# Issuing the retention projection's evacuation and RoPE inside the previous step's second half

**Profiler page.** How to read it: one execution, slowest core, us unless ns; L and a number is a source line. 1 busy time by engine, 2 the same in 40 slices (tenths; PEclk the granted TensorE clock), 3 DMA queues, 4 the chain that set the end, 5 groups by cost and what they waited for, 6 DMA issues and landing times.

```text
span 3135.5 us, 34336 instructions; the slowest of 8 cores (3072.8 to 3135.5 us)
## 1 busy us (share of the span) xinstructions
PE 1798.1 (57%) x9928; PEld 957.9 (31%) x9928; DVE 991.9 (32%) x3022; ACT 730.2 (23%) x1924; POOL 116.9 (4%) x354
## 2 busy tenths in 40 slices
PE   0145255276555676646677556567584667665665
PEld 0133233255333332313333223333132333232222
DVE  1233333244214432313432221443221443222322
ACT  2111221212123222212222221222221222211221
POOL 0000000000001100000110000110000010000000
PEclk9976676597779996769898688888697989777886
DMA  5999899844442222342222134222135223124443
GB/s 177 303 283 291 251 293 285 258 124 129 135 158 61 61 108 81 114 161 81 61 101 81 70 141 153 61 68 108 54 115 193 69 61 108 54 94 166 120 159 101
DMA packets 200023, 430.35 MB, mean 137 GB/s; under 512 B 6816, under 2 KB 159520, under 8 KB 173536
## 3 DMA queue, kind: packets, MB, share of 16 engines
q1 hardware_dynamic: 199840, 428.16, 43.0%
HBM read 364.04 MB, written 64.09 MB: 137 GB/s over the span
## 4 chain that ended last, share of the span: by engine, by line
PE 38%; DMA 23%; ACT 13%; DVE 13%; issue 9%; SPq 2%; DVEq 1%; ACTq 0%
PE PJ L515 23%; DMA x<-w_u 10%; PE PJ L814 5%; DMA ub<-scr_w 4%; DMA y_main<-x 2%; DMA sgg<-x_main 2%; DMA x<-x_pre 2%; SPq L272 2%; PE PJ L750 2%; ACT os L597 2%; DVE r L485 2%; ACT pexp L770 1%; ACT junk L600 1%; ACT os L557 1%; ACT vd L538 1%
## 5 line engine op out<-in xcount | busy, mean ns | idle before, releaser
L515 PE MATMUL PJ<-ub,hT 128*128 128x256 bf16 (+4 forms) x6080 | 1208.5, 358 | 249.0 <-DMA ub<-scr_w 248.8
L515 PEld LDWEIGHTS PJ<-ub,hT 128*128 128x128 bf16 (+1 forms) x6080 | 632.3, 107 | 671.1 <-issue 351.8
L485 DVE TENSOR_TENSOR r<-PJ,ropeB 128x128 f32<-128x128 f32 (+2 forms) x272 | 97.9, 360 | 607.8 <-ACT vd L538 357.4
L814 PE MATMUL PJ<-ub,mixT 128*128 128x512 bf16 (+1 forms) x1152 | 261.0, 388 | 1.4 <-DMA ub<-scr_w 1.4
L583 PE MATMUL STP<-vd,qk 128*128 128x128 bf16 (+1 forms) x272 | 63.6, 234 | 201.1 <-DVE Sf L604 185.4
L597 ACT ACTIVATE os<-SO 128x128 f32<-128x128 f32 (+1 forms) x144 | 39.8, 277 | 572.2 <-PE TR L577 380.3
L440 PE MATMUL TR<-identb,xb 128*128 128x128 bf16 x352 | 41.0, 309 | 217.4 <-DVE xb L433 217.4
L814 PEld LDWEIGHTS PJ<-ub,mixT 128*128 128x128 bf16 (+1 forms) x1152 | 114.3, 100 | 140.1 <-issue 13.9
L608 POOL CAST Sb<-Sf 128x128 bf16<-128x128 f32 x176 | 51.8, 294 | 2801.7 <-PE TR L577 1815.0
L587 PE MATMUL SO<-qkT 128*128 128x128 bf16 (+1 forms) x144 | 32.7, 227 | 203.8 <-DVE qkT L581 203.7
L538 ACT ACTIVATE vd<-PJ,cstt 128x128 bf16<-128x128 f32 (+1 forms) x272 | 97.6, 359 | 154.0 <-PE PJ L515 99.1
(11 more groups left out here) (106 smaller groups left out, 1715.8 us busy)
## 6 DMA issues: line engine op xcount, KB each, us to landing
ub<-scr_w SPq DMA_DIRECT2D x57, 2048.0 KB, 8.1
x<-w_u SPq DMA_DIRECT2D x76, 1024.0 KB, 16.9
ub<-scr_w SPq DMA_DIRECT2D x40, 1536.0 KB, 7.8
scr_w<-mixT SPq DMA_DIRECT2D x84, 512.0 KB, 14.8
ub<-scr_w SPq DMA_DIRECT2D x32, 1024.0 KB, 17.1
x<-x_pre SPq DMA_DIRECT2D x16, 1024.0 KB, 14.0
x<-x_main SPq DMA_DIRECT2D x16, 1024.0 KB, 12.2
y_main<-x SPq DMA_DIRECT2D x16, 1024.0 KB, 4.4
```

Of the source, the lines that this page charges most:

```text
L485: P.op("vector", lambda e: e.tensor_tensor(out=r1[:T, 0:ns, :], in0=X, in1=A, op=ALU.mult), reads=[b_PJ[pj], b_rope], writes=[b_r1])
L515: return [(lambda kc=kc: P.op("tensor", lambda e: e.matmul(PJ[pj][:T, :ncols], lhsT=hT[:, kc, t * 128:t * 128 + T], rhs=ub[i][:, kc, c0:c0 ...
L814: return [(lambda kc=kc: P.op("tensor", lambda e: e.matmul(PJ[pj][:T, :], lhsT=mixT[:, kc, t * 128:t * 128 + T], rhs=ub[i][:, kc, :], star ...
```

**Old kernel.**

| | before |
|---|---|
| median of 2 runs, us | 3137.59 (3124.54 to 3150.64) |
| profiled execution, us | 3137.03 |
| span in the trace, slowest core, us | 3135.5 (cores: 3072.8 to 3135.5) |
| PE / DVE / ACT busy, us | 1798.1 / 991.9 / 730.2 |
| chain that ended last | PE 38%, DMA 23%, ACT 13%, DVE 13%, issue 9% |

**Task.**

```python
rq, rk = rope(rq, pos), rope(rk, pos) * 128 ** -0.5
# per head and chunk of L tokens, S0 the state before it
scores = (q @ k.T) * decay                     # causal
o      = scores @ v + (q @ S0) * q_decay
S_new  = gamma ** L * S0 + (k * k_decay).T @ v
ro     = head_groupnorm(o, g_ret) * silu(rg)
```

**Patch.**

`rope2` returns its four operations as a list instead of issuing them, and a retention step offers its evacuation as a list of five operations (`evl`). When there is a `B` of the step before, `run_stream` no longer issues the evacuation ahead of it: the list is put into a queue, `B` takes two from it behind its `qkT` copies (`vd`, first RoPE operation), two behind `scm` (second and third), and what is left (the addition that writes `qk`) follows the end of `B`. In the pre pass `B` takes none, so all five follow its end. No operation is added or removed.

```diff
@@ rope2
-            P.op("vector", ... r1 = X * A ...)
-            P.op("vector", ... r2[0:64] = X[64:128] * B1 ...)
-            P.op("vector", ... r2[64:128] = X[0:64] * B2 ...)
-            P.op("vector", ... qk[p] = r1 + r2 ...)
+            return [
+                lambda: P.op("vector", ... r1 = X * A ...),
+                lambda: P.op("vector", ... r2[0:64] = X[64:128] * B1 ...),
+                lambda: P.op("vector", ... r2[64:128] = X[0:64] * B2 ...),
+                lambda: P.op("vector", ... qk[p] = r1 + r2 ...),
+            ]
@@
+        def evdrip(n):
+            q_ = ust.get("evq")
+            while q_ and n > 0:
+                q_.pop(0)()
+                n -= 1
@@ ret_steps
-                def ev(t=t, T=T, st_=st_):
+                def evl(t=t, T=T, st_=st_):
                     p, pj = st_["p"], st_["pj"]
                     vc = 128 if pre else 256
-                    P.op("scalar", ... vd[p] ...)
-                    rope2(pj, 1 if pre else 2, T, t, p)
+                    return [lambda: P.op("scalar", ... vd[p] ...)] + rope2(pj, 1 if pre else 2, T, t, p)
+
+                def ev(evl=evl):
+                    for f_ in evl():
+                        f_()
@@ Bf, only in the main blocks and the sample block
                         evac(qkT[:, 1, :T], TR[ti][:, 128:128 + T], [b_TR[ti]], [b_qkT], eng="scalar")
                         P.op("vector", ... qkT[:, 0, :T] = TR * dqT ...)
+                        evdrip(2)
...
                         P.op("vector", ... scm = SC * ginv * mask ...)
+                        evdrip(2)
                         drip(8)
@@
-                steps.append(dict(prep=prep, evac=ev, B=Bf, flush=False))
+                steps.append(dict(prep=prep, evac=ev, evl=evl, B=Bf, flush=False))
@@ run_stream
-                stp["evac"]()
+                if prevB is not None and "evl" in stp:
+                    ust["evq"] = stp["evl"]()
+                else:
+                    ust["evq"] = None
+                    stp["evac"]()
...
                     prevB()
+                    evdrip(100)
+                    ust["evq"] = None
                     run_deferred(False)
```

More of the change, by code:

```diff
@@ L484, in rope2 @@
             B2 = ropeB[:T, t, 192:256].unsqueeze(1).broadcast_to([T, ns, 64])
[L485 to L492, removed]
+            return [
+                lambda: P.op("vector", lambda e: e.tensor_tensor(out=r1[:T, 0:ns, :], in0=X, in1=A, op=ALU.mult),
+                             reads=[b_PJ[pj], b_rope], writes=[b_r1]),
+                lambda: P.op("vector", lambda e: e.tensor_tensor(out=r2[:T, 0:ns, 0:64], in0=X[:, :, 64:128], in1=B1, op=ALU.mult),
+                             reads=[b_PJ[pj], b_rope], writes=[b_r2]),
+                lambda: P.op("vector", lambda e: e.tensor_tensor(out=r2[:T, 0:ns, 64:128], in0=X[:, :, 0:64], in1=B2, op=ALU.mult),
+                             reads=[b_PJ[pj], b_rope], writes=[b_r2]),
+                lambda: P.op("vector", lambda e: e.tensor_tensor(out=qk[p][:T, 2 - ns:2, :], in0=r1[:T, 0:ns, :], in1=r2[:T, 0:ns, :], op=ALU.add),
+                             reads=[b_r1, b_r2], writes=[b_qk[p]]),
+            ]
         ust = {"loaded": {}, "seq": [], "stepno": 0, "drip": None, "pre": False, "deferred": [], "wrate": 1}
@@ L533, in prep @@
                     return proj_mm(t, T, i, 256 if pre else 384, st_["pj"], c0=(128 if pre else 0))
-                def ev(t=t, T=T, st_=st_):
+                def evl(t=t, T=T, st_=st_):
                     p, pj = st_["p"], st_["pj"]
                     vc = 128 if pre else 256
-                    P.op("scalar", lambda e: e.activation(out=vd[p][:T, :], in_=PJ[pj][:T, vc:vc + 128], func=AF.Copy, scale=dkg[T][:T, h:h + 1]),
-                         reads=[b_PJ[pj]] + CR, writes=[b_vd[p]])
-                    rope2(pj, 1 if pre else 2, T, t, p)
+                    return [lambda: P.op("scalar", lambda e: e.activation(out=vd[p][:T, :], in_=PJ[pj][:T, vc:vc + 128], func=AF.Copy,
+                                                                          scale=dkg[T][:T, h:h + 1]),
+                                         reads=[b_PJ[pj]] + CR, writes=[b_vd[p]])] + rope2(pj, 1 if pre else 2, T, t, p)
+                def ev(evl=evl):
+                    for f_ in evl():
+                        f_()
                 def tail():
```

**After the run.** The kernel now needs 5.2% less time.

The kernel after the change takes 2967.52 us (median of 12 runs), the kernel before 3131.42 us (10 runs). The ratio is 0.9478, 95% interval 0.9442 to 0.9513: faster by 5.2%, about 163 us. A few runs of either kernel in which one die was slowed are in the medians but not in the ratio.

The account below looks back on a forecast made before the run. The prediction took TensorE's 203.7 us wait at the score matmul for VectorE's qkT as the cost; 70 to 75 per cent of it, about 150 us, was to go, giving 2987 us, range 2940 to 3045.

Parts of the forecast that it names:

- The wait that goes: Main blocks' score matmul: with RoPE's 1.46 us and part of vd's 0.36 us gone, TensorE's wait shrinks 1.94 to about 0.3 us.
- The gain of a step: Retention step of the main blocks: about 1.2 us left after 0.4 us comes back.
- new wait for qk: Next step's transposes wait for the addition writing qk, now ending behind scm and the state update: 0.4 us a step.
- remaining 0.3 us at the score matmul: Score matmul: wait for VectorE's qkT still left after the change, about 0.3 us a step.
- The total: Whole kernel: 70 to 75 per cent of the 203.7 us wait saved, about 150 us.
- The pre pass: Pre pass: waits for weights and only changes order, so nothing gained.
- The tails once per head: Tails once per head in the retention stages: unchanged.
- The other side: Transposes wait for late qk, all 203.7 us move there, time near 3140 us; chance of within 2% was 0.07.
- The clock: TensorE's clock, 0.91 in the main blocks' retention stage: may gain slightly as idling falls; nothing counted.

**Why the prediction was right.**

The predicted time was 2987 us, within 2940 to 3045; measured were 2967.52.

The main cause. Before the change each retention step ran one chain through three engines: the output matmul, ScalarE's os and junk (the output and its squares), ScalarE's vd, VectorE's four RoPE operations, VectorE's qkT, the score matmul, eight projection matmuls, the next output matmul. RoPE needs nothing from os, junk or vd, but the program keeps readers of one PSUM buffer on different engines in order, vd read PJ first, and ScalarE runs in order. The change takes vd and RoPE out from ahead of qkT, and the step falls from 5.03 to 3.49 us. TensorE's wait for qkT fell from 203.7 to 9.6 us over the kernel. That the serial chain was the cost, and not RoPE's place in itself, is shown by two runs. With RoPE put back ahead of qkT but freed of vd, so that it runs beside os and junk, the kernel still took only 0.9505 of the time before. With one wait for junk added to that, it took 0.9851, and the score matmul's wait went from 65.9 to 176.3 us.

As for the reader order, the Trainium skill (PSUM — Partial Sum Buffer, section "PSUM bank collisions raise a hardware error") says that two engines may not access one bank at once in the same partitions, reads against reads included. A program has to order such readers, and their order is a dependency that the data don't show. No run here shows a collision.

Point by point:

- The wait that goes. The prediction read TensorE's wait for qkT as the cost and named RoPE and vd ahead of it. That was right. Its words credit RoPE's 1.46 us ahead of qkT with the gain, which is half of the mechanism: the same 1.46 us cost little (a step of 3.75 us, with RoPE put back ahead of qkT) once they no longer start behind vd.
- The gain of a step, estimated at 1.2 us, was 1.54. This is the term that was mis-sized. The new wait for qk was estimated at 0.4 us and measured at 0.38. The error lies in adding it to a remaining 0.3 us at the score matmul. While TensorE waits for qk, ScalarE already goes on with os and junk. Its qkT copy follows junk and starts 1.10 us after the output matmul's start either way, whether the transposes come 0.06 us behind that matmul (with RoPE put back ahead) or 0.60 us (with the change). TensorE's own work ahead of the score matmul moves back with the transposes, and the score matmul then waits for nothing: one of the two waits is paid, not both.
- The total, estimated at 150 us. The retention stages of the four main blocks fell from 193.5 to 157.8 us each and that of the sample block from 103.3 to 92.9, 153 us in all. That this is so near is luck in part. A gain of 1.2 of 1.94 us is 62 per cent of the wait, or 126 us; the 70 to 75 per cent that the prediction took has no term behind it. Measured, the score matmul's and the transposes' waits together fell by more, from 203.7 to 34.0 us. The 22 steps of a stage that lie within a head fell from 5.11 to 3.51 us (means of all cores), 35.1 of the 35.7 us; the last two gained 1.5 us, and the seven that hold the tail of a head, at a lower clock, lost 0.9.
- The rest. The mean span of the 8 cores fell by 161 us, so about 8 us lie outside the stages: 6 in the three stretches between main stages, 5 up to the first of them, and 3 the other way in the stretch ahead of the sample block. The pre pass alone varied from 849 to 893 us over the cores of kernels with the same pre pass. These 8 us are not explained by a run.
- The pre pass, for which nothing was counted. On the slowest core TensorE's state matmul there waited 185.4 us for the state update and now waits 181.5 us for qk (170.3 on core 1, which was the slowest before): the wait changed its name and kept most of its length.
- The tails once per head, counted as unchanged. In the second block's stage TensorE waits 25.8 us for them, after 25.6. The steps that hold them took 9.99 us before and 10.11 after, so nothing was gained there.
- The other side. Had the transposes' wait for the late qk been as long as the old one, nothing would have been won. It is 24.4 us. VectorE, which writes qk, is busy for 83 us of the second block's 160 us of stage, so it has room to write it in time.
- The clock, for which a small gain was thought possible. It went the other way, from 0.90 to 0.85 in the second block's stage; after the change the lower level stands there in the steps with a tail.

**What to carry to other kernels.**

When an engine idles behind a short operation, follow the chain back past the engine named, to the first link that has no need of the one before it; here that was RoPE behind vd, joined by nothing but the order of two readers of one buffer. In this loop of one chain over three engines, moving any one such link off it gave nearly the whole gain (0.9505 and 0.9519 of the time before by two different cuts, 0.9478 by both). What is moved still needs a place where nothing urgent stands behind it: all of RoPE in one piece ahead of scm (the scaled scores, which the output matmul waits for) took 8 us a block. Two waits of one loop are not to be added without looking, since the first one paid can hide the second, as the 0.38 us for qk hid the estimated 0.3 us for qkT here.

**What the runs showed of the hardware.**

The granted clock of TensorE fell although it idled less. In the second block's retention stage it was 0.89 to 0.91 over the 8 cores before the change and 0.85 or 0.86 after it. With RoPE back ahead and freed of vd it was 0.90 to 0.92, and with vd back ahead 0.90 or 0.91. Windows of the whole stage, of the kernel with RoPE ahead, to be held against that of the change above, and of single steps of core 1, the first two before the change (a step with a tail, a step within a head), the last two after it (a step within a head, a step with a tail):

```profile
1367.00:1527.00 160.00, 115.89 (x725) 65.10 (x723) 82.33 (x290) 60.31 (x242) 21.50 (x64) 0.93 0.27 86
```

```profile
1484.14:1493.60 9.46, 5.66 (x30) 3.18 (x31) 4.27 (x15) 3.50 (x13) 1.84 (x6) 0.82 0.00 0
1493.60:1498.63 5.03, 3.09 (x24) 1.83 (x22) 2.15 (x7) 1.16 (x6) 0.28 (x1) 1.00 0.72 202
```

```profile
1427.07:1430.56 3.49, 3.11 (x22) 1.91 (x22) 2.15 (x8) 1.17 (x6) 0.30 (x2) 1.00 1.00 318
1434.06:1444.28 10.22, 6.26 (x29) 3.27 (x29) 4.58 (x19) 3.74 (x13) 1.89 (x5) 0.67 0.01 2
```

In the two windows of 160 us TensorE did nearly the same 720 matmuls, at 0.85 and at 0.93. The windows of steps say where the lower level, 1.2 GHz, stands. In the second block's stage after the change, all 192 steps without a tail had a clock of 1.00 (8 cores), and every step that holds a tail, in which TensorE idles for 3.2 us or more, had a lower one: 0.66 to 0.71 in 53 of 56, 0.82 in the other three. Before the change it was 0.66 to 0.70 in 25 of the 56 and 0.81 to 0.83 in the rest, and 11 of the 192 other steps were below 1.00 as well. With RoPE back ahead, and with vd back ahead, 9 of the 56 were under 0.75. A step with a tail took 10.11 us in the mean of the main stages with the change, 9.68 with RoPE back ahead and 9.66 with vd back ahead. So the change's own order has the shortest steps within a head (means of 3.51 us, against 3.72 and 3.70) and gives a part of that back in the tails.

The Trainium skill (TensorE: Matmul & The Clock Gate, Part 1) says that the clock follows how busy the engine has recently been. The trace agrees in so far as the lower level stands, after the change, only in the steps with the tail's idling. But that idling is about as long in the two kernels (3.19 us at the least before, 3.24 after), so why it costs more clock after the change stays open. No run tested it.
